# One transfer for a head's cached keys, issued behind the former head's scores

## The diff under test

The two transfers of a head's cached keys become one, issued where the larger one was, one step behind the former head's scores. The addition `k_join` waits for this transfer. In the plan, `k_norm` no longer keeps 13 us from the former addition, and `k_join` of heads 1 to 7 stands at least `LANDS` = 14 us of TensorE work behind the step after the former scores. `b` is the step of the former head's scores, so the stages that follow from `k_join` (the store and the scores) move with it.

```diff
+LANDS = 14
...
-    start, b, d, copied, joined = first + 1, first, first, first, first
+    start, b, d, copied = first + 1, first, first, first
...
-        n = max(begins(2.5, n), b + 1, begins(13, joined))
+        n = max(begins(2.5, n), b + 1)
         at("dve", n, "k_norm", t)
         keep(t + HEADS0, 0, n)
         start = begins(3, n)
-        n = begins(1, n)
-        joined = n + 2
+        n = max(begins(1, n), begins(LANDS, b + 1) if t else n)
         at("dve", n, "k_join", t)
-        at("sp", n + 3, "past_k_shared", t + 1)
...
                 if what == "past_k" and t < H:
                     if t:
                         sp.wait_ge(sc_done, t)
-                    sp.dma_start(past_k[:, 0:PAST0], a["past_k"][t][:, 0:PAST0]).then_inc(past_landed, 16)
+                    sp.dma_start(past_k[:], a["past_k"][t]).then_inc(past_landed, 16)
...
-                if what == "past_k_shared" and t < H:
-                    if t:
-                        sp.wait_ge(kn_ready, t)
-                    sp.dma_start(past_k[:, PAST0:PAST], a["past_k"][t][:, PAST0:PAST]).then_inc(shared_k_landed, 16)
...
-                    for what in ("past_k_shared", "past_k", "past_v_shared", "past_v"):
+                    for what in ("past_k", "past_v_shared", "past_v"):
                         stage(what, 0)
...
                     dve.wait_ge(k_normed, t + 1)
-                    dve.wait_ge(shared_k_landed, 16 * (t + 1))
+                    dve.wait_ge(past_landed, 16 * (t + 1))
                     dve.tensor_tensor(kn[:, 0:SHARED], kn[:, 0:SHARED], past_k[:, PAST0:PAST], ALU.add).then_inc(kn_ready, 1)
```

More of the change, by code:

```diff
@@ L516, in build @@
         kv_kept, sel_ready, past_landed, pastv_landed = sem("kv_kept"), sem("sel_ready"), sem("past_landed"), sem("pastv_landed")
-        shared_k_landed, shared_v_landed = sem("shared_k_landed"), sem("shared_v_landed")
+        shared_v_landed = sem("shared_v_landed")
         sc_done, max_ready, exp_done = sem("sc_done"), sem("max_ready"), sem("exp_done")
```

## The program it belongs to

```python
q = _rmsnorm(q.reshape(B, T, N_HEADS, HEAD_DIM), q_g)
k = _rmsnorm(k.reshape(B, T, N_HEADS, HEAD_DIM), k_g)
...
def _fox_sample(q, k_new, v_new, logf_new, k_cache, v_cache, logf_cache):
    k_all = jnp.concatenate([k_cache.astype(k_new.dtype), k_new], axis=1)
    v_all = jnp.concatenate([v_cache.astype(v_new.dtype), v_new], axis=1)
    ...
    s = jnp.einsum('bqhd,bkhd->bhqk', q, k_all, preferred_element_type=jnp.float32) * scale
    ...
    s = jnp.where(mask, s + bias, -jnp.inf)
    p = jax.nn.softmax(s, axis=-1)
    out = jnp.einsum('bhqk,bkhd->bqhd', p.astype(v_all.dtype), v_all)
```

## Baseline

| | before |
|---|---|
| time, median of 3 runs | 624.76 us (623.84 to 624.95) |
| the profiled execution | 625.72 us, span of its slowest core 624.0 us |
| TensorE busy | 590.4 us, 95% |
| VectorE busy | 473.4 us, 76% |
| ScalarE busy | 369.1 us, 59% |
| granted TensorE clock of the slowest core | 0.979 |
| DMA | 192.53 MB, mean 309 GB/s |
| past_k transfers | 8 of 288 KB, 11.1 us to landing; 8 of 224 KB, 12.8 us |

### One profiled run, no edit

How to read it: one execution, slowest core, us unless ns; L and a number is a source line. 1 busy time by engine, 2 the same in 40 slices (tenths; PEclk the granted TensorE clock), 3 DMA queues, 4 the chain that set the end, 5 groups by cost and what they waited for, 6 DMA issues and landing times.

```text
span 624.0 us, 8542 instructions; the slowest of 8 cores (617.9 to 624.0 us)
## 1 busy us (share of the span) xinstructions
PE 590.4 (95%) x3146; PEld 399.5 (64%) x3146; DVE 473.4 (76%) x500; ACT 369.1 (59%) x467; POOL 177.4 (28%) x147
## 2 busy tenths in 40 slices
PE   6477999999999999999999999999999979999986
PEld 4144666667767777676777777776665646555544
DVE  2533333334879779699999998869899779789896
ACT  4432333336656666656656394566966998577673
POOL 3000000000000000099999709999940000000000
PEclk9769899999999999999999999999999989999999
DMA  8999999999999999999999999979999999999992
GB/s 224 310 341 309 343 332 317 335 335 320 336 306 273 323 310 337 307 318 306 295 325 297 293 347 269 332 245 259 325 318 337 339 320 315 324 329 348 310 344 90
DMA packets 58941, 192.53 MB, mean 309 GB/s; under 512 B 10144, under 2 KB 11552, under 8 KB 58313
## 3 DMA queue, kind: packets, MB, share of 16 engines
q1 hardware_dynamic: 58900, 191.99, 96.4%
HBM read 190.62 MB, written 1.34 MB: 308 GB/s over the span
## 4 chain that ended last, share of the span: by engine, by line
PE 68%; DMA 17%; DVE 7%; SPq 3%; ACT 3%; issue 2%; ACTq 0%; DVEq 0%
PE ps L1512 25%; DMA w_raw<-in_w 17%; PE ps L1493 16%; PE ps L1304 8%; DVE w_lo L947 6%; PE ps L1542 3%; PE ps L1274 3%; PE ps L1430 2%; PE ps L1449 2%; ACT w_hi L714 2%; SPq L630 2%; PE ps L1529 2%; PE ps L1322 2%; SPq L574 1%; ACT L721 1%
## 5 line engine op out<-in xcount | busy, mean ns | idle before, releaser
L947 DVE TENSOR_TENSOR w_lo<-w_raw,w_hi 128x1024 fp32r<-128x1024 f32 (+1 forms) x242 | 317.5, 1341 | 71.6 <-ACT w_hi L714 70.5
L714 ACT ACTIVATE w_hi<-w_raw 128x1024 fp32r<-128x1024 f32 (+1 forms) x242 | 247.0, 1047 | 143.1 <-DMA w_raw<-in_w 69.9
L697 POOL TENSOR_TENSOR taps<-ext,conv_w 128x296 f32<-128x296 f32 x62 | 80.1, 1293 | 281.4 <-DVE ext L1106 276.9
L1512 PE MATMUL ps<-w_hi,h_hi 128*74 128x512 f32 (+1 forms) x288 | 115.1, 400 | 3.5 <-DVE w_lo L947 3.5
L1512 PE MATMUL ps<-w_lo,h_hi 128*74 128x512 f32 (+1 forms) x288 | 113.5, 394 | 0.0
L1512 PE MATMUL ps<-w_hi,h_lo 128*74 128x512 f32 (+1 forms) x288 | 113.4, 394 | 0.0
L703 POOL TENSOR_TENSOR acc<-taps,acc 128x296 f32<-128x296 f32 x58 | 87.0, 1499 | 0.0
L1512 PEld LDWEIGHTS ps<-w_hi,h_hi 128*74 128x74 f32 (+1 forms) x288 | 43.0, 149 | 27.0 <-DVE w_lo L947 6.3
L1512 PEld LDWEIGHTS ps<-w_lo,h_hi 128*74 128x74 f32 (+1 forms) x288 | 42.9, 149 | 23.5 <-issue 0.4
L1493 PE MATMUL ps<-h_hi,w_hi 128*128 128x512 f32 x144 | 56.9, 395 | 0.0
L1512 PEld LDWEIGHTS ps<-w_hi,h_lo 128*74 128x74 f32 (+1 forms) x288 | 43.1, 150 | 21.1 <-issue 0.4
(11 more groups left out here) (193 smaller groups left out, 744.4 us busy)
## 6 DMA issues: line engine op xcount, KB each, us to landing
w_raw<-in_w SPq DMA_DIRECT2D x322, 512.0 KB, 12.2
w_raw<-in_w_kv SPq DMA_DIRECT2D x16, 448.0 KB, 12.6
x_t<-in_x SPq DMA_DIRECT2D x4, 1024.0 KB, 11.7
past_v<-in_past_v SPq DMA_DIRECT2D x8, 320.0 KB, 8.8
past_k<-in_past_k SPq DMA_DIRECT2D x8, 288.0 KB, 11.1
past_v<-in_past_v SPq DMA_DIRECT2D x8, 256.0 KB, 9.9
past_k<-in_past_k SPq DMA_DIRECT2D x8, 224.0 KB, 12.8
x_own<-in_x_own SPq DMA_DIRECT2D x1, 512.0 KB
```

Of the source, the lines that this page charges most:

```text
L697: pool.tensor_tensor(taps[:, w % 2], ext[:, four, w:w + OWN], conv_w[:, four, w:w + 1].broadcast_to([P, HC, OWN]), ALU.mult).then_inc(conv ...
L714: act.activation(w_hi[:, s % PARTS, 0:w], w_raw[:, n % RING, 0:w], ACT.Copy).then_inc(hi_ready, 1)
L947: dve.tensor_tensor(w_lo[:, n % RING, 0:w], w_raw[:, n % RING, 0:w], w_hi[:, s % PARTS, 0:w].bitcast(F32), ALU.subtract).then_inc(lo_ready, 1)
L1512: mm = pe.matmul(ps[0:WIN - first, chunk_bank(name, c)], x[:, k, first:WIN], w[:, CW * kk:CW * (kk + 1)], start=(k == 0 and m == 0), stop= ...
```

## Measured

The kernel now needs 1.4% more time.

The kernel with the change took 635.6 us (median of 5 runs, 634.18 to 636.2), the kernel before beside it 624.76 us. The ratio of the two kernels is 1.0138, with a 95% interval of 1.0113 to 1.0163. That is 8.6 us of 624.76, while the two medians lie 10.8 us apart; in the later experiments the kernel before had medians of 626.9 and 626.5 us, which agrees better with the ratio, and the text goes by ratios. By either figure the change made the kernel slower and the time lies above the range of the prediction, 621.8 to 627.8 us. All ratios are of runs in the faster of two states in which every kernel here is found; in the slower one the cores of a die show a lower granted clock.

The account below looks back on a forecast made before the run. The prediction took TensorE to set the pace, with its work unchanged and the removed issues off its path. The only term was -0.3 us from easier DMA, giving 624.5 us, range 621.8 to 627.8.

Parts of the forecast that it names:

- What bounds the stretch: TensorE sets the pace from 220 to 440 us, at full clock; VectorE has no spare time from 285 to 350.
- The time of the addition: Head 2's addition moves to about 250 us, 14 us of TensorE work behind the scores; 11 us remain, 6 needed.
- Within a piece or two: The scores of heads 1 to 3 should stay within a piece or two of their places.
- The last heads: Head 7's scores follow at 431.11 us; its cached keys can leave at 383.4, so nothing of the change reaches it.
- The transfers: Two rows of 2304 and 1792 bytes merged to one of 4096 may ease the DMA engines: -0.3 us.
- The strongest way to the other side: Additions wait 1 to 2 us on VectorE for keys, 285 to 350 us; four heads cost about 3 us: 628 us.

## Afterwards

### Why the prediction was wrong

The main cause of the 8.6 us (ratio 1.0138, 1.0113 to 1.0163) is a wait that the prediction did not look at. A head's store reads the same tile that the next head's normalization overwrites. The change moved the addition, and with it the store, about eleven steps later for heads 2 to 4, and it took away the 13 us that the old plan kept between an addition and the next normalization. The normalization of heads 3 and 4 then waited on VectorE until the former store had landed, 5.85 us at the longest on the slowest core: store issued at 307.95 us, landed at 314.35, normalization begun at 314.47. With a second tile for the normalized keys, and nothing else altered in the plan of the changed kernel, the ratio fell to 1.0062 (1.0039 to 1.0086), which is 4.7 us less. The same second tile on the kernel before gave 0.9999.

- **What bounds the stretch.** The prediction held that TensorE sets the pace from 220 to 440 us and that VectorE has no slack from 285 to 350. Right: on the slowest core TensorE stood idle for 4.6 us behind VectorE's wait for the store, and for 1.48 us more behind a late addition.
- **The time of the addition.** It forecast an addition pushed to some 14 us behind the former scores, with 11 us left to its own scores and 6 needed. This is the step that failed. It followed the addition forward to the scores alone. The other reader of the result, the store, and the next writer of the tile were put at nothing, although the diff shows the 13 us removed. The plan's steps told it: the store of head 2 moved from 125 to 136, while the normalization of head 3 moved from 135 to 137. Putting the 13 us back, with one transfer and the late additions kept, gave 1.0031 (1.0010 to 1.0053).
- **"Within a piece or two" for heads 1 to 3.** In the plan the scores moved by two steps, as forecast. But the additions moved further than forecast, since the 14 us count from the end of the step behind the former scores: head 2's addition began at 266.85 us on the slowest core, 21.8 us behind the start of head 1's scores, and not near 250. Of the 11 us that the prediction saw between addition and scores, head 2 kept 4.8 us (267.98 to 272.81 us). Head 3 kept nothing: its addition stands one step in front of its scores, and they waited for it for 1.48 us. With two tiles and head 0's normalization in its old step, TensorE still idled 2.61 us in front of head 5's scores, for an addition that stood behind two weight splits. With the additions also held only 10 us instead of 14 behind the former scores, which puts those of heads 2 to 5 five to eight steps earlier, the ratio went from 1.0030 to 1.0004. The intervals overlap; that the gap in front of head 5's scores, 1.5 to 2.7 us on the 8 cores, was gone on all of them bears the reading out.
- **A term not seen at all.** Without the 13 us, head 0's normalization stands two steps earlier. That pulled head 1's root ahead of the copy of the queries on ScalarE, with a table load of 1.28 us, and head 0's scores came 2.61 us late on the slowest core. With two tiles, putting the old step back closed that gap on the slowest core, and the ratio fell from 1.0062 to 1.0030, again with overlapping intervals.
- **The last heads.** The scores of heads 6 and 7 kept their steps (192 and 216); for head 7 that was the forecast. The delay reached them from upstream: head 7's scores started at 444.40 us on the slowest core, against 431.11 before.
- **The transfers.** Fewer and longer rows were to give -0.3 us, the only term of the sum. No run shows it. With the two old transfers and the new plan the kernel took 1.0197 (1.0118 to 1.0276) of the time before, with one transfer 1.0138, intervals that overlap; and with the plan mended the one transfer stood at 1.0004.
- **The strongest way to the other side.** It had the right engine and stretch, VectorE from 285 to 350 us in front of the weight splits, but the wrong wait (the keys' landing) and a third of the price (3 us). Its working does not add up either: four waits of 1 to 2 us are 4 to 8 us, and nothing is said of why only 3 should count. No kernel with the addition held 14 us behind the scores shows a wait for the keys on any core. That this way ends in the right direction is luck, as its wait did not occur.

Why one wait costs so much: behind the waiting normalization stood the splits that TensorE needs, and VectorE began none of them before it. ScalarE had the high parts of two more pieces ready at 311.43 us, while VectorE stood idle until 314.47 and began the two splits at 315.24. The Trainium skill says the same in general (Perfetto Trace Analysis, section Tensor Engine Instruction: TensorE's queue can be reordered within limits, those of VectorE and ScalarE are strictly first in, first out), and the trace agrees.

The clock added to it on the slowest core. Right behind the gap of 2.61 us, from 206.90 to 212.05 us, the granted clock was 0.50 of full speed, the lower of TensorE's two levels (1.2 and 2.4 GHz), and the matmuls of head 0's scores took 3.65 us against 1.84 at 1.00 before. A piece of 24 matmuls behind the last gap took 7.09 us against 5.46, at a mean of 0.77. The two come to 3.4 us. The chain of waits after:

```profile
204.31 2.61 issue
...
208.40 3.65 PE ps L1425 x6
...
328.40 0.50 PE ps L1404
...
329.13 7.09 PE ps L1488 x24
```

The size of each smaller term stays open: the order on ScalarE and the late additions are seen in the traces, but the ratios that would part them overlap.

### What to carry to other kernels

When a stage moves later in a static plan, list every reader of its result and the next writer of its tile, and check each of those distances against the landing time of whatever transfer stands between, counted from when its queue will really issue it. A spacing term that a change deletes may guard more than one thing: find out what before judging the change. Where the distance can't be kept, a second tile buys it, here for 2 KB per partition.

### What the runs showed of the hardware

- A store of 37 KB took a median of 12.0 us from issue to landing in the kernel before (6.0 to 13.9) and 7.2 us in the changed one (3.7 to 15.2). The weight transfers of 512 KB beside it took medians of 12.2 and 11.5 us: with the DMA engines 0.99 busy, as around it in the kernel before, the small store took as long as the large load.
- An instruction that waited for such a store began 0.04 to 0.12 us behind the landing that the profile gives, in 16 cases on 8 cores.
- The profile put the wait for the store down to "issue" in the list of waits, and the chain gives the store an end that is only the end of VectorE's instruction before. Issue time plus time to landing named the store, and a second tile proved it.
